# Who issues the small transfers of the dilated heads: GpSimd's queue or ScalarE's

## The chip, the core and the metric

The kernel runs on one core of one Trainium2 chip. TensorE (PE) multiplies, VectorE (DVE) and ScalarE (ACT) evict and compute, GpSimd (POOL) adds, and SyncE (SP) issues most transfers. The metric is the device time of one execution in microseconds; less is better.

## The reference, cut to what matters

The program is a two-layer encoder over two sequences of 512 tokens, all in fp32. Layer A has eight heads of dilated window attention; each head joins three groups of dilation 1, 4 and 16 by the log-sum-exp of their scores:

```python
s = jnp.where(valid[None, :, :, None], s + bias[None, None, None], NEG)
m = jnp.max(s, axis=-1, keepdims=True)
p = jnp.exp(s - m)
l = jnp.sum(p, axis=-1, keepdims=True)
o = jnp.einsum('bnrhij,bnjrhe->bnirhe', (p / l).astype(v.dtype), vn)
lse = (m + jnp.log(l))[..., 0]
...
wts = jax.nn.softmax(jnp.stack(lses, 0), axis=0)
o = jnp.sum(wts[..., None] * jnp.stack(outs, 0).astype(F32), axis=0)
```

Before that stands the projection `z = h @ w_in`, with 1024 inputs; it is most of the work.

## The kernel before, in words

The change lies in the function `dilated`. The projection runs there as a Strassen-like scheme. A pair of weight columns takes seven products (`OPS`), a head has five pairs, so a head is 35 slots, numbered u = 0 to 34. In a slot TensorE makes one product (`product`, L307 to L315): 12 matmuls of 128x512 with the weights in a high and a low part. After the product come the attention matmuls of that slot: scores in slots 20 to 27 (`scores`, L961), transposes of the values (`turn_values`, L992) in slots 26 to 29, 33 and 35, transposes of the probabilities (`turn_probs`, L981) in slots 29 to 36, and the weighted values in slots 35 and 38. Slots from 35 on lie in the first slots of the next head.

Each engine has its own instruction list written out by slot. Nothing is scheduled dynamically; an engine waits at each semaphore in its order.

- ScalarE in slot u: eviction of product u-1 (`evict_act`, L815), the high split of the weights of slot u+4 (`op_split_hi`, L282), then attention: in slots 21 to 28 two exps of the scores (`exps`, L1053 and L1055), in slots 30 on the copy of turned probabilities (`move_probs`, L1073), in slots 27 and 31 one tiny exp (`weights`, L1060).
- VectorE in slot u: addition of product u-1 (`evict_dve`, L824), the low split of slot u+4 (`op_split_lo`, L286), then the scores' bias and maximum (`softmax_in`, L1143 to L1149), the copy of turned values (`move_values`, L1187), in slots 27 and 31 the join of the groups (`join`, L1156 to L1172), in slots 30 and 34 the scaling of the first group's probabilities (`scale_natural`, L1179).
- GpSimd: four sums for each pair (`weight_sum`, n = 1 to 4, at L261, L265, L269, L273). n = 1 and 2 wait for loads, and n = 3 waits for the low split of the pair's first product. The loads of a pair's A22 and A21 wait for the low split of the fourth product of the pair ahead of it.

Group 1 has its tokens in natural order over partitions, groups 2 and 3 in residue order. So maxima and sums of group 1 have to change partitions before the join, and its factors afterwards. For each head and sequence that is four small transfers through memory, each behind a semaphore: `stats_out` (`stat_mem` from `nat`, 4 KB in pieces of 8 bytes), `stats_in` (`both` from `stat_mem`), `factors_out` (`fac_mem` from `fac`, 2 KB) and `factors_in` (`fac_nat` from `fac_mem`). Sequence 1 is worked first, then sequence 0. GpSimd issues all four, between its sums.

Of the kernel before, what the change touches and what calls it, by code (L numbers as in the profile page):

```python
# [28 lines left out]
P = 128  # L29
# [5 lines left out]
NT = TOK // P  # L35
# [8 lines left out]
RES = 4  # L44
# [70 lines left out]
def build(nc, A):  # L115
    with ExitStack() as top:
# [710 lines left out]
        def dilated(qkv, work, h_hi, h_lo, y_stored, ended):  # L827
# [7 lines left out]
            with ExitStack() as st:  # L835
                q0, k0 = qkv[:, 0, :], qkv[:, 1, :]
                x = [work[:, s * 8 * 2 * P:(s + 1) * 8 * 2 * P].rearrange("p (t k) -> p t k", t=8) for s in range(NS)]
                v = work[:, 4096:4096 + NG * NT * HD].rearrange("p (g t e) -> p g t e", g=NG, t=NT)
# [3 lines left out]
                nat = [sb(f"nat{s}", [P, RES, 2], stack=st) for s in range(NS)]  # L842
                both = [sb(f"both{s}", [P, 2, RES, 2], stack=st) for s in range(NS)]
                top_, inv = (sb(n, [P, RES], stack=st) for n in ("top", "inv"))
                down, part = (sb(n, [P, 2, RES], stack=st) for n in ("down", "part"))
                fac = [sb(f"fac{s}", [P, 2, RES], stack=st) for s in range(NS)]
                fac_nat = [sb(f"fac_nat{s}", [P, RES], stack=st) for s in range(NS)]
                stat_mem = [scratch(f"stat_mem{s}", (SEQ, 2)) for s in range(NS)]
# [16 lines left out]
                def ordinal(h, s):  # L865
                    return NS * h + 1 - s
# [36 lines left out]
                @block.gpsimd  # L903
                def _(pool):

                    nc.clear_and_free_semaphores(ended)

                    def stats_out(h, s):
                        pool.wait_ge(exp_done, NT * h + TPS * (1 - s) + TPS)
                        pool.dma_start(stat_mem[s].rearrange("(b p) v -> p b v", p=P), nat[s][:]).then_inc(stat_out, 16)  # L910

                    def stats_in(h, s):
                        pool.wait_ge(stat_out, 16 * ordinal(h, s) + 16)
                        pool.dma_start(both[s][:, 0, :, :], stat_mem[s].rearrange("(i r) v -> i r v", r=RES))\
                            .then_inc(stat_in, 16)

                    def factors_out(h, s):
                        pool.wait_ge(fac_done, ordinal(h, s) + 1)
                        pool.dma_start(fac_mem[s].rearrange("(i r) -> i r", r=RES), fac[s][:, 0, :]).then_inc(fac_out, 16)

                    def factors_in(h, s):
                        pool.wait_ge(fac_out, 16 * ordinal(h, s) + 16)
                        pool.dma_start(fac_nat[s][:], fac_mem[s].rearrange("(b p) -> p b", p=P)).then_inc(fac_in, 16)

                    def next_slopes(h):

                        pool.wait_ge(max_done, NT * h + NT)
                        pool.tensor_tensor(bias.rearrange("p r k -> p (r k)"), bias.rearrange("p r k -> p (r k)"),
                                           half_col[:].to_broadcast([P, 8 * P]), ALU.mult).then_inc(bias_ready, 1)

                    def head(h):
                        j = PAIRS_HEAD * h
                        for p in range(2 if h == 0 else 1, PAIRS_HEAD - 1):
                            for n in range(1, 5):
                                weight_sum(pool, j + p, n)
                        weight_sum(pool, j + 4, 1)
                        weight_sum(pool, j + 4, 2)
                        stats_out(h, 1)
                        weight_sum(pool, j + 4, 3)
                        stats_in(h, 1)  # L940
                        weight_sum(pool, j + 4, 4)
                        factors_out(h, 1)
                        factors_in(h, 1)
                        stats_out(h, 0)
                        stats_in(h, 0)
                        weight_sum(pool, j + 5, 1)
                        weight_sum(pool, j + 5, 2)
                        factors_out(h, 0)
                        weight_sum(pool, j + 5, 3)
                        weight_sum(pool, j + 5, 4)  # L950
                        factors_in(h, 0)
                        next_slopes(h)
                    for h in range(H8):
                        head(h)
                    for m in range(1, MEM_HEADS):
                        for n in range(1, 5):
                            weight_sum(pool, PAIRS_HEAD * H8 + m, n)
# [91 lines left out]
                def _(act):  # L1049
                    def exps(h, n):  # L1050
# [4 lines left out]
                        act.activation(x[s][:, TPS + t, :], x[s][:, TPS + t, :], ACT.Exp, bias=both[s][:, 1, t, 0:1],  # L1055
                                       accum_out=both[s][:, 1, t, 1:2]).then_inc(exp_done, 1)

                    def weights(h, s):
                        act.wait_ge(down_done, ordinal(h, s) + 1)
                        act.activation(down[:], down[:], ACT.Exp).then_inc(weight_done, 1)  # L1060
# [42 lines left out]
                    def attention(h, u):  # L1103
                        if SC < u <= SC + 8:
                            exps(h, u - SC - 1)
                        if u - 1 in TURN:
                            move_probs(h, TURN[u - 1])
                        if u in (27, 31):
                            weights(h, 1 if u == 27 else 0)

                    def head(h, before, start, slots):
                        gating = slots < SLOTS_HEAD
# [1609 lines left out]
```

## Time and profile before

| | before |
|---|---|
| median of 3 runs | 2139.26 us (2137.62 to 2141.16) |
| the profiled execution | 2149.78 us, span 2148.0 us |
| TensorE busy | 2070.1 us, 96% of the span |
| VectorE, ScalarE, GpSimd busy | 53%, 37%, 18% |
| mean granted clock of TensorE | 0.987 |

The span runs from the first to the last instruction of one profiled execution. Issuing of transfers and waiting are not counted as busy. The dilated heads take about 87 to 1047 us of it.

### The profile page before, as it was taken

The page shows a single profiled execution, that of the slowest core. Times are in us where ns is not written, and L with a number is a line of the kernel's source. Part 1 is how long each engine was busy: PE and PEld are TensorE (multiplying, and loading weights), DVE is VectorE, ACT ScalarE, POOL GpSimd, SP SyncE. Part 2 cuts the span into 40 slices and gives each one's busy share as a digit, 9 for nine tenths or more (in the row PEclk, how much of TensorE's full clock was granted, in tenths as well). Part 3 has the DMA queues.
Part 4 walks back from the last instruction along what each step waited for, and adds up shares of the span by engine and source line. Part 5 has one row for each costly group of instructions (what it writes and reads, how often), then busy time and mean ns, then how long its engine had stood idle before and what let it go on. Part 6 is the DMA issues. An engine that isn't in the chain of part 4 may idle for free. (4 is left out here: it accounts for less than half of the span.)

```text
span 2148.0 us, 28360 instructions
## 1 busy us (share of the span) xinstructions
PE 2070.1 (96%) x10045; PEld 1672.3 (78%) x10045; DVE 1137.6 (53%) x2011; ACT 800.6 (37%) x1456; POOL 393.7 (18%) x329
## 2 busy tenths in 40 slices
PE   7899999999999999999999899899999999999998
PEld 5678788787888788787887677687888788867786
DVE  7655464636455464636444422586878784334222
ACT  5443343434343343434334411445354543224210
POOL 2323232322223232322210011300101010000020
PEclk9999999999999999999999999899999999999998
DMA  7222212121122112221314421311111111512422
GB/s 241 65 64 61 58 50 73 51 67 49 59 64 63 55 49 73 54 64 49 123 46 156 157 59 49 104 30 30 50 31 48 35 43 40 152 58 91 137 60 97
DMA packets 208838, 155.91 MB, mean 73 GB/s; under 512 B 8379, under 2 KB 196101, under 8 KB 208134
## 3 DMA queue, kind: packets, MB, share of 16 engines
q1 hardware_dynamic: 204386, 149.25, 22.7%
q0 software_dynamic: 3584, 4.48, 1.0%
q10 hardware_dynamic: 804, 1.33, 0.2%
q8 instruction: 39, 0.64, 0.1%
q14 instruction: 25, 0.20, 0.0%
HBM read 130.56 MB, written 24.48 MB: 72 GB/s over the span
## 5 line engine op out<-in xcount | busy, mean ns | idle before, releaser
L286 DVE TENSOR_TENSOR w_lo<-w_raw,w_hi 128x512 fp32r<-128x512 f32 x303 | 278.2, 919 | 349.3 <-ACT w_hi L282 348.6
L210 PE MATMUL z_ps<-b_parts,w_hi 128*128 128x512 f32 x704 | 285.5, 406 | 5.4 <-ACT g_gate L220 1.8
L212 PE MATMUL z_ps<-b_parts,w_lo 128*128 128x512 f32 x704 | 279.5, 397 | 0.0
L211 PE MATMUL z_ps<-b_parts,w_hi 128*128 128x512 f32 x704 | 279.4, 397 | 0.0
L282 ACT ACTIVATE w_hi<-w_raw 128x512 fp32r<-128x512 f32 x308 | 192.7, 626 | 225.7 <-PE z_ps L315 105.4
L313 PE MATMUL z_ps<-ah_hi,w_hi 128*128 128x512 f32 x608 | 246.2, 405 | 5.9 <-ACT qkv L815 4.5
L315 PE MATMUL z_ps<-ah_hi,w_lo 128*128 128x512 f32 x608 | 241.2, 397 | 0.0
L314 PE MATMUL z_ps<-ah_lo,w_hi 128*128 128x512 f32 x608 | 240.8, 396 | 0.0
L210 PEld LDWEIGHTS z_ps<-b_parts,w_hi 128*128 128x128 f32 x704 | 133.6, 190 | 40.2 <-issue 7.7
L212 PEld LDWEIGHTS z_ps<-b_parts,w_lo 128*128 128x128 f32 x704 | 133.5, 190 | 31.7
L211 PEld LDWEIGHTS z_ps<-b_parts,w_hi 128*128 128x128 f32 x704 | 133.8, 190 | 29.9 <-issue 0.5
L195 DVE TENSOR_TENSOR w_lo<-w_raw,w_hi 128x1024 fp32r<-128x1024 f32 (+1 forms) x49 | 79.5, 1623 | 130.1 <-ACT w_hi L191 129.9
L313 PE MATMUL t_ps<-ah_hi,w_hi 128*128 128x512 f32 x352 | 142.8, 406 | 2.2 <-ACT qkv L815 2.2
L313 PEld LDWEIGHTS z_ps<-ah_hi,w_hi 128*128 128x128 f32 x608 | 115.3, 190 | 31.5 <-ACT qkv L815 4.9
L314 PE MATMUL t_ps<-ah_lo,w_hi 128*128 128x512 f32 x352 | 138.8, 394 | 0.0
L315 PE MATMUL t_ps<-ah_hi,w_lo 128*128 128x512 f32 x352 | 138.7, 394 | 0.0
L315 PEld LDWEIGHTS z_ps<-ah_hi,w_lo 128*128 128x128 f32 x608 | 115.0, 189 | 26.7
L314 PEld LDWEIGHTS z_ps<-ah_lo,w_hi 128*128 128x128 f32 x608 | 115.2, 189 | 24.1
L815 ACT ACTIVATE qkv<-z_ps 128x512 f32<-128x512 f32 (+2 forms) x132 | 65.4, 514 | 153.4 <-PE z_ps L315 152.4
L261 POOL TENSOR_TENSOR w_raw<-w_raw 128x512 f32<-128x512 f32 x44 | 58.7, 1333 | 322.6 <-DMA w_raw<-in_a_win 305.9
L313 PE MATMUL s_ps<-ah_hi,w_hi 128*128 128x512 f32 x272 | 110.7, 407 | 0.0
L314 PE MATMUL s_ps<-ah_lo,w_hi 128*128 128x512 f32 x272 | 107.5, 395 | 0.0
(410 smaller groups left out, 3826.5 us busy)
## 6 DMA issues: line engine op xcount, KB each, us to landing
w_raw<-in_a_win SPq DMA_DIRECT2D x220, 256.0 KB, 3.0
w_raw<-in_b_win SPq DMA_DIRECT2D x33, 512.0 KB, 4.0
y_scratch<-y SPq DMA_DIRECT2D x16, 512.0 KB, 2.7
w_raw<-in_a_wout SPq DMA_DIRECT2D x8, 768.0 KB, 5.5
w_raw<-in_b_wout SPq DMA_DIRECT2D x8, 768.0 KB, 5.7
xt_scratch<-xb SPq DMA_DIRECT2D x1, 4096.0 KB, 12.1
y_scratch<-g_gate SPq DMA_DIRECT2D x8, 512.0 KB, 3.8
b_wkv<-in_b_wmem SPq DMA_DIRECT2D x8, 512.0 KB, 6.3
```

Source lines behind the costliest of these rows:

```text
L195: dve.tensor_tensor(w_lo[slot][:, 0:nk, :], w_raw[slot][:, 0:nk, :], w_hi[slot][:, 0:nk, :].bitcast(F32), ALU.subtract).then_inc(lo_done, 1)
L210: pe.matmul(z_ps[s][:, 0:width], w_hi[slot][:, k, :], hi[k][:, tok], start=(k == 0), stop=False)
L211: pe.matmul(z_ps[s][:, 0:width], w_hi[slot][:, k, :], lo[k][:, tok], start=False, stop=False)
L212: mm = pe.matmul(z_ps[s][:, 0:width], w_lo[slot][:, k, :], hi[k][:, tok], start=False, stop=(k == nk - 1))
L261: pool.tensor_tensor(raw["X"], raw["A21"], raw["A22"], ALU.add).then_inc(s_sum, 1)
L282: act.activation(op_ring(w_hi, u), op_raw[i], ACT.Copy).then_inc(hi_op, 1)
L286: eng.tensor_tensor(op_ring(w_lo, u), op_raw[i], op_ring(w_hi, u).bitcast(F32), ALU.subtract).then_inc(lo_op, 1)
L313: pe.matmul(out, a_hi[:, k, :], h_hi[:, i, k, :], start=first, stop=False, skip_group_check=True)
L314: pe.matmul(out, a_hi[:, k, :], h_lo[:, i, k, :], start=False, stop=False, skip_group_check=True)
L315: mm = pe.matmul(out, a_lo[:, k, :], h_hi[:, i, k, :], start=False, stop=(k == 3), skip_group_check=True)
L815: part = act.activation(o, b, func)
```

## The change

The four functions that issue the small transfers move from GpSimd's list to ScalarE's. ScalarE calls them at the end of fixed slots: `stats_out` in 24 and 28 (sequence 1, sequence 0), `stats_in` in 25 and 29, `factors_out` in 28 and 32, `factors_in` in 29 and 33. The semaphores and the data are the same. GpSimd keeps the sums and `next_slopes`.

```diff
@@ gpsimd, head(h)
-                        weight_sum(pool, j + 4, 1)
-                        weight_sum(pool, j + 4, 2)
-                        stats_out(h, 1)
-                        weight_sum(pool, j + 4, 3)
-                        stats_in(h, 1)
-                        weight_sum(pool, j + 4, 4)
-                        factors_out(h, 1)
-                        factors_in(h, 1)
-                        stats_out(h, 0)
-                        stats_in(h, 0)
-                        weight_sum(pool, j + 5, 1)
-                        weight_sum(pool, j + 5, 2)
-                        factors_out(h, 0)
-                        weight_sum(pool, j + 5, 3)
-                        weight_sum(pool, j + 5, 4)
-                        factors_in(h, 0)
+                        for p in (4, 5):
+                            for n in range(1, 5):
+                                weight_sum(pool, j + p, n)
                         next_slopes(h)
@@ scalar
+                    def stats_out(h, s):
+                        act.wait_ge(exp_done, NT * h + TPS * (1 - s) + TPS)
+                        act.dma_start(stat_mem[s].rearrange("(b p) v -> p b v", p=P), nat[s][:]).then_inc(stat_out, 16)
+
+                    def stats_in(h, s):
+                        act.wait_ge(stat_out, 16 * ordinal(h, s) + 16)
+                        act.dma_start(both[s][:, 0, :, :], stat_mem[s].rearrange("(i r) v -> i r v", r=RES))\
+                            .then_inc(stat_in, 16)
+
+                    def factors_out(h, s):
+                        act.wait_ge(fac_done, ordinal(h, s) + 1)
+                        act.dma_start(fac_mem[s].rearrange("(i r) -> i r", r=RES), fac[s][:, 0, :]).then_inc(fac_out, 16)
+
+                    def factors_in(h, s):
+                        act.wait_ge(fac_out, 16 * ordinal(h, s) + 16)
+                        act.dma_start(fac_nat[s][:], fac_mem[s].rearrange("(b p) -> p b", p=P)).then_inc(fac_in, 16)
@@ scalar, attention(h, u), at its end
+                        if u in (24, 28):
+                            stats_out(h, 1 if u == 24 else 0)
+                        if u in (25, 29):
+                            stats_in(h, 1 if u == 25 else 0)
+                        if u in (28, 32):
+                            factors_out(h, 1 if u == 28 else 0)
+                        if u in (29, 33):
+                            factors_in(h, 1 if u == 29 else 0)
```

What this does to the order of instructions is shown at three places. First ScalarE in slots 24 to 26 of a head, before; `w_hi` from `w_raw` is the high split, `work` from `work` an exp:

```order
L1053 ACTIVATE work,nat1<-work,nat1 128x256
L1055 ACTIVATE work,both1<-work,both1 128x256
L280 ISA
L86 REGISTER_ALU
L282 ACTIVATE w_hi0<-w_raw0 128x512
L1052 REGISTER_ALU
L1053 ACTIVATE work,nat0<-work,nat0 128x256
L1055 ACTIVATE work,both0<-work,both0 128x256
L280 REGISTER_ALU
L86 REGISTER_ALU
L282 ACTIVATE w_hi1<-w_raw1 128x512
```

The same place in the changed kernel, from the end of slot 24:

```order
L1030 DMA stat_mem1<-nat1 128x4x2
L280 ISA
L86 REGISTER_ALU
L282 ACTIVATE w_hi0<-w_raw0 128x512
L1022 REGISTER_ALU
L1023 ACTIVATE work,nat0<-work,nat0 128x256
L1025 ACTIVATE work,both0<-work,both0 128x256
L1033 ISA
L1034 DMA both1<-stat_mem1 128x8
L280 REGISTER_ALU
L86 REGISTER_ALU
L282 ACTIVATE w_hi1<-w_raw1 128x512
```

One transfer now stands between the exps of slot 24 and the split of slot 25, and one, behind a wait for the first to land, between the exps of slot 25 and the split of slot 26. Second, ScalarE from the end of slot 28 to slot 30 in the changed kernel; before, the same rows stood there without the four DMAs and the ISA row ahead of one of them:

```order
L1025 ACTIVATE work,both0<-work,both0 128x256
L1030 DMA stat_mem0<-nat0 128x4x2
L1039 DMA fac_mem1<-fac1 128x4
L1081 REGISTER_ALU
L813 REGISTER_ALU
L815 ACTIVATE qkv<-s_ps 128x512
L282 ACTIVATE w_hi0<-w_raw0 128x512
L1033 ISA
L1034 DMA both0<-stat_mem0 128x8
L1043 DMA fac_nat1<-fac_mem1 128x4x1
L813 REGISTER_ALU
L815 ACTIVATE qkv<-t_ps 128x512
```

Two transfers now stand ahead of the eviction of product 28, and two ahead of that of product 29. Third, GpSimd from the second sum of a head's last pair to the sums of the pair after it, before (L261, L265, L269 and L273 are n = 1 to 4):

```order
L265 TENSOR_TENSOR w_raw1<-w_raw0 128x512
L910 DMA stat_mem1<-nat1 128x4x2
L269 TENSOR_TENSOR w_raw0<-w_raw0,w_raw1 128x512
L914 DMA both1<-stat_mem1 128x8
L273 TENSOR_TENSOR w_raw1<-w_raw0,w_raw1 128x512
L919 DMA fac_mem1<-fac1 128x4
L923 DMA fac_nat1<-fac_mem1 128x4x1
L910 DMA stat_mem0<-nat0 128x4x2
L914 DMA both0<-stat_mem0 128x8
L261 TENSOR_TENSOR w_raw0<-w_raw1 128x512
L265 TENSOR_TENSOR w_raw1<-w_raw0 128x512
L919 DMA fac_mem0<-fac0 128x4
```

And in the changed kernel:

```order
L265 TENSOR_TENSOR w_raw1<-w_raw0 128x512
L269 TENSOR_TENSOR w_raw0<-w_raw0,w_raw1 128x512
L273 TENSOR_TENSOR w_raw1<-w_raw0,w_raw1 128x512
L261 TENSOR_TENSOR w_raw0<-w_raw1 128x512
L265 TENSOR_TENSOR w_raw1<-w_raw0 128x512
L269 TENSOR_TENSOR w_raw0<-w_raw0,w_raw1 128x512
L273 TENSOR_TENSOR w_raw1<-w_raw0,w_raw1 128x512
L911 TENSOR_TENSOR work<-work,half_col 128x1024
```

The sums now follow each other with only their own waits between them, so each may run earlier than before.

## Rows read from the trace of the kernel before

**Rows 1.** The page, part 1: busy time, share and instructions of each engine

```profile
PE 2070.1 (96%) x10045; PEld 1672.3 (78%) x10045; DVE 1137.6 (53%) x2011; ACT 800.6 (37%) x1456; POOL 393.7 (18%) x329
```

**Rows 2.** Timeline of PE: start, length; slot 35 of heads 0, 3, 4, 7

```profile
183.18 1.89 PE L1014 MATMUL o_ps<-work 128*128 128x256 f32 x8
...
546.85 1.89 PE L1014 MATMUL o_ps<-work 128*128 128x256 f32 x8
...
666.06 1.89 PE L1014 MATMUL o_ps<-work 128*128 128x256 f32 x8
...
1029.46 1.89 PE L1014 MATMUL o_ps<-work 128*128 128x256 f32 x8
```

**Rows 3.** Waits of PE over the span: total, times, longest us

```profile
PE s_ps L972 <- DVE mx L1145: 9.8, 12, 1.3
...
PE v_ps L1001 <- DVE work L1187: 3.5, 7, 0.6
```

**Rows 4.** Timelines of DVE and POOL, slot 25 of heads 0, 3 and 4

```profile
143.53 2.56 DVE L286 TENSOR_TENSOR w_lo<-w_raw,w_hi 128x512 fp32r<-128x512 f32 x1 [1.03 <-ACT w_hi L282]
...
507.02 2.60 DVE L286 TENSOR_TENSOR w_lo<-w_raw,w_hi 128x512 fp32r<-128x512 f32 x1 [0.96 <-ACT w_hi L282]
...
628.46 0.69 DVE L286 TENSOR_TENSOR w_lo<-w_raw,w_hi 128x512 fp32r<-128x512 f32 x1 [0.96 <-ACT w_hi L282]
...
506.91 0.81 POOL L910 DMA_DIRECT2D stat_mem<-nat  x1 [10.87 <-ACT work L1055]
507.75 1.31 POOL L269 TENSOR_TENSOR w_raw<-w_raw 128x512 f32<-128x512 f32 x1
```

**Rows 5.** Timeline of ACT, head 4, slots 25 and 28 to 30

```profile
627.82 0.61 ACT L282 ACTIVATE w_hi<-w_raw 128x512 fp32r<-128x512 f32 x1
...
642.78 0.18 ACT L1055 ACTIVATION_READ_ACCUMULATOR work<-work,both 128x1 f32 x1
643.26 0.60 ACT L815 ACTIVATE qkv<-s_ps 128x512 f32<-128x512 f32 x1 [0.30 <-PE v_ps L1001]
...
646.98 0.59 ACT L1073 ACTIVATE work<-t_ps 128x512 f32<-128x512 f32 x1
```

**Rows 6.** Timeline of DVE, head 4, slots 27 to 29

```profile
635.21 0.69 DVE L286 TENSOR_TENSOR w_lo<-w_raw,w_hi 128x512 fp32r<-128x512 f32 x1
...
640.16 0.68 DVE L286 TENSOR_TENSOR w_lo<-w_raw,w_hi 128x512 fp32r<-128x512 f32 x1
...
641.76 0.68 DVE L1187 COPY work<-v_ps 128x512 f32<-128x512 f32 x1
...
645.02 0.68 DVE L1187 COPY work<-v_ps 128x512 f32<-128x512 f32 x1
```

**Rows 7.** Timeline of PE, head 4, ends of slots 28, 29 and 30

```profile
642.49 0.66 PE L1001 MATMUL v_ps<-ident,qkv 128*128 128x128 f32 x4
...
645.76 0.66 PE L1001 MATMUL v_ps<-ident,qkv 128*128 128x128 f32 x4
...
649.49 0.60 PE L989 MATMUL t_ps<-ident,work 128*128 128x128 f32 x4
```

**Rows 8.** Line L910: issue, ns, min/median/max; then issue to landing

```profile
L910 POOL DMA_DIRECT2D stat_mem<-nat x16: 762/788/925, 143.3 to 1006.7; - x16
...
DMA to landing us min/median/max: 3.3/4.1/5.1
```

**Rows 9.** Timeline of ACT in the prologue; then a DMA issue of SP

```profile
50.49 0.33 ACTq L627 DMA_DIRECT2D k_scratch<-y  x1
50.87 0.63 ACT L282 ACTIVATE w_hi<-w_raw 128x512 fp32r<-128x512 f32 x1 [0.40 <-ACT y L625]
...
ident<-in_c_ident SPq DMA_DIRECT2D x1, 64.0 KB, 1.9
```

**Rows 10.** Timelines of DVE and POOL, an earlier pair of head 4

```profile
589.54 0.68 DVE L286 TENSOR_TENSOR w_lo<-w_raw,w_hi 128x512 fp32r<-128x512 f32 x1
...
594.43 1.29 POOL L261 TENSOR_TENSOR w_raw<-w_raw 128x512 f32<-128x512 f32 x1 [9.30 <-DMA w_raw<-in_a_win]
```

More of the change, by code:

```diff
@@ L906, in _ @@
                     nc.clear_and_free_semaphores(ended)
[L908 to L923, printed above, removed]
                     def next_slopes(h):
```

## The prediction

> **What bounds the kernel now.** The page's busy times come first: TensorE is busy for 2070 of 2148 us, no other engine for more than 1138 [rows 1]. So only what makes TensorE wait counts, and a change on the other engines is worth what it puts into or takes out of those waits. Next comes TensorE's timeline, read at the same instruction of each head. From slot 35 of head 0 to that of head 7 it takes 1029.46 - 183.18 = 846.28 us for seven heads. One of them, from head 3's to head 4's, takes 666.06 - 546.85 = 119.21 us; the other six take (846.28 - 119.21)/6 = 121.18 us each [rows 2]. Nothing in the program makes head 4 different, and it is 1.97 us shorter. The waits of TensorE name the place: 9.8 us for the maximum ahead of the next scores and 3.5 us for copies of turned values, both VectorE's, in slots 21 to 29 [rows 3].
>
> VectorE's timeline in slot 25 shows what head 4 lacks. The low split there takes 2.60 us in head 3 and 0.69 us in head 4. In head 3 it starts 0.11 us after GpSimd began to issue the transfer of the statistics. It ends at 509.62, which is 0.56 us after the end of GpSimd's sum that follows this transfer (507.75 + 1.31 = 509.06); in head 4 it got through at once [rows 4]. The long form stands in slot 25 of seven heads, the first of them head 0 with 2.56 us, and not in head 4. I read it as VectorE being held out until GpSimd's transfer and sum are both done, with a near tie deciding who comes first.
>
> By the page "SBUF — State Buffer" of the Trainium skill (who interferes with whom), VectorE and GpSimd share one port pair under an exclusive lock, and who starts first holds it for a whole instruction. The trace agrees with the exclusion (2.60 against 0.69 us).
>
> **What the change removes.** The transfer ahead of sum n = 3 goes. This sum then starts right behind the low split of slot 24, and n = 4 follows 1.4 us later, so they run beside the maxima of slot 24 and end before the low split of slot 25, which the change puts back by 0.4 us. The 2.6 us form should go. It costs 1.97 us a head. The profiled execution has it in seven of eight heads, 13.8 us. It is 10.5 us above the median of the runs shown (2149.78 against 2139.26), and those runs differ by 3.5 us, about two such stalls; seven of eight is near the most there can be. For the median I take six heads: 6 x 1.97 = 11.8 us gained. The bounds are four and eight heads, 7.9 and 15.8 us.
>
> **What it adds, read in head 4**, the one without the stall.
>
> First, the price of an issue on ScalarE. In the prologue a split that follows an issue waits 0.40 us from the end of the eviction ahead of it, 0.33 us of which are the issue itself [rows 9]. I take 0.40 us for one, 0.75 us for two in a row. GpSimd's issue of the same transfer takes 0.79 us and is the upper bound [rows 8]; below 0.2 us I see no reason to go.
>
> Step A: slots 24 and 25, two issues, 0.80 us. In slots 24 to 27 the engines hand one thing round: high split, low split, maximum, exps, next high split. At 627.82 the split starts as the exps end [rows 5], so ScalarE has no gap there and an issue moves all that follows. The wait in `stats_in` should cost nothing: ScalarE returns 3.7 us after its issue, and GpSimd's transfers landed after 3.3 to 5.1 us, 4.1 at the median, of which about half a microsecond is its longer issue [rows 8]. A landing as late as 5.1 us costs 1.4 us more. VectorE's low splits at 635.21 and 640.16 come later by 0.80 us.
>
> Step B: the new neighbour of the low split at 640.16. The loads of the next pair wait for the low split of slot 27 (635.21). In an earlier pair the same split ended at 590.22 and sum n = 1 started at 594.43, 4.2 us later [rows 10]. From its end at 635.90, before any shift, n = 1 would start at 640.1; the low split of slot 28 starts at 640.16 [rows 6], and both move together with step A. Before, GpSimd was behind its transfers then and came to this sum only near 649 us. Now the 1.29 us sum comes just ahead of the split. By rows 4 VectorE ends 0.56 us after such a sum: 640.1 + 1.29 + 0.56 = 641.95 in place of 640.84, so 1.1 us. Bounds 0 and 1.3 us.
>
> The maximum of slot 28 and the copy of the values follow. The copy ends at 642.44 and TensorE wants it at 642.49 [rows 6, 7], so A + B = 1.9 us reach TensorE there, less 0.05.
>
> Step C: the two issues at the end of slot 28. ScalarE's exps end at 642.96 and its eviction starts at 643.26, waiting for TensorE [rows 5]. With 0.75 us between them it starts 0.45 us after that, and passes it to the split, the low split and the copy that ends at 645.70, wanted at 645.76 [rows 6, 7]. So 0.45 us more.
>
> Step D: in slot 29 `stats_in` for sequence 0 has to wait: its transfer is issued only about 1.9 us before. What is queued behind it is the eviction of product 29, the split of slot 34 and the copy of turned probabilities, for which TensorE waits at the end of slot 30 (649.49, moved to 651.8). The issue moves to 644.9. With the median landing of 4.1 us it is 649.0, two issues make 649.75, and eviction, split and copy at 0.6 each [rows 5] make 651.55: in time. With 5.1 us it is 0.7 us too late. I take 0, bounds 0 and 0.7. The transfers from slot 32 on stand before gaps of about 2 us in ScalarE's list and cost nothing; so does GpSimd's relief, since no one waited for its sums.
>
> By the page "DMA: Bandwidth & Descriptors" (specifications) first bytes come after about 0.6 us from ScalarE's queue and 1 us from GpSimd's; no row here has a transfer of pieces that small from ScalarE. By it steps A and D would have 0.4 us more room, and the sum stays.
>
> **The sum.** 0.80 + 1.1 + 0.45 - 0.05 = 2.3 us in each of eight heads, 18.4 us lost; 11.8 gained; +6.6 us. Against the profiled execution's own seven stalls it is +4.6 us. On the median: 2139.3 + 6.6 = 2146 us, 0.3% slower. About 0.2%, 4.3 us, is what a measurement tells from no change.
>
> **The rivals.**
>
> No new collision (step B is 0, because the loads land earlier or later than in the quiet pairs, or the split wins the tie): 8 x 1.2 - 11.8 = -2 us, 2137 us. For it speaks that the margin is under 0.1 us; against it that the split, the four scalings ahead of it and the sum together cover almost 2 us. Chance 0.18.
>
> Faster, by one mechanism: GpSimd's issuing is what holds VectorE up, and an issue on ScalarE costs its list 0.2 us or less. Then C vanishes and A is 0.4 us or less; with B at 0 that is 8 x 0.35 - 13.8 = -11 us, 2128 us. The point that decides is the issue's price: at 0.40 us without step B the two sides already come near a tie. Against it stands the 0.40 us of rows 9. Chance 0.15. The skill's rule, on that SBUF page (the "DVE blocks DMA" box), is to issue from ScalarE's or SyncE's queue to escape the lock, and by it alone the result would be this one.
>
> Dearer issues: 512 pieces of 8 bytes take as long to issue on ScalarE as on GpSimd, 0.79 us [rows 8], or late landings hold ScalarE in slots 25 and 29. Then A is 1.6, C about 1.25, D 0.7: 4.6 us with B, 8 x 4.6 - 11.8 = +25 us, 2164 us. Chance 0.17.
>
> The change moves nothing that TensorE sees, since its steps fall into gaps that I read wrongly: 2139 us. Chance 0.05.
>
> **How the numbers follow.** The forecast has 0.45 and by itself goes from 2141 to 2152 us (four to eight stalls gained, an issue of 0.35 to 0.45 us). Of it 0.08 fall below +0.2%. Slower: 0.37 + 0.17 = 0.54. Same: 0.08 + 0.05 + 0.15 of the first rival = 0.28. Faster: 0.15 + 0.03 = 0.18. The range goes into the second and third rivals until a tenth is left at each end: 2133 to 2163 us.
>
> **What would show it.** In the trace of the changed kernel: no low split over 2 us in slot 25; ScalarE's split of slot 25 about 0.40 us behind the exps; a low split of about 1.8 us in slot 28 with a sum just ahead of it; TensorE waiting for the copies of turned values in slots 28 and 29, 1.9 and 0.4 us; ScalarE waiting 2 us in slot 29 for the statistics to land. The period from head to head should be near 121.5 us, and alike for all heads. An issue well over 0.4 us, or a low split in slot 28 at 0.69 us, makes the prediction wrong, upwards or downwards.

## The result and the profile after

The changed kernel takes 2147.8 us (median of 6 runs, 2146.2 to 2153.6) against 2138.5 us before (median of 6, 2137.6 to 2141.2). The ratio is 1.0046, with a 95% interval from 1.0033 to 1.0059: it is slower, by a little more than what can be told from no change. The forecast was 2146 us.

One thing looks odd at once. The profiled execution took 2147.75 us here, which is the median; the profiled execution of before took 2149.78 us, 11 us above its median. So the two traces alone would say that nothing was lost. What follows has to explain both.

The page of the changed kernel, parts 1 (answering [rows 1]); GpSimd has 64 instructions and 42 us less, VectorE 32 us less:

```profile
span 2145.8 us, 28374 instructions
...
PE 2070.5 (96%) x10045; PEld 1670.7 (78%) x10045; DVE 1105.1 (52%) x2011; ACT 802.2 (37%) x1456; POOL 352.1 (16%) x265
```

The waits of TensorE in the dilated heads (140 to 1032 us), total, times and longest. They answer to [rows 3]; the wait for the maxima has all but gone (9.8 to 1.7 us) and that for the turned values has nearly tripled:

```profile
PE v_ps L971 <- DVE work L1183: 10.0, 19, 0.7
PE s_ps L942 <- DVE mx L1141: 1.7, 6, 0.3
```

Timeline of TensorE at slot 35 of heads 0, 3, 4 and 7, answering to [rows 2]:

```profile
181.47 1.89 PE L984 MATMUL o_ps<-work 128*128 128x256 f32 x8
...
544.24 1.89 PE L984 MATMUL o_ps<-work 128*128 128x256 f32 x8
...
664.89 1.89 PE L984 MATMUL o_ps<-work 128*128 128x256 f32 x8
...
1028.31 1.89 PE L984 MATMUL o_ps<-work 128*128 128x256 f32 x8
```

Seven heads take 846.84 us, 120.98 us each; the shortest period is 120.65 us, among others this one from head 3 to head 4, the longest 121.51. Before, head 4 took 119.21 and the others 121.18 us.

Timelines of VectorE and GpSimd in head 4, slots 24 to 29. They answer to [rows 4, 6]: the low splits of slots 24, 25, 28 and 29, then the four sums with the scaling in between:

```profile
622.37 0.69 DVE L286 TENSOR_TENSOR w_lo<-w_raw,w_hi 128x512 fp32r<-128x512 f32 x1 [2.22 <-ACT w_hi L282]
...
626.44 0.69 DVE L286 TENSOR_TENSOR w_lo<-w_raw,w_hi 128x512 fp32r<-128x512 f32 x1 [1.66 <-ACT w_hi L282]
...
638.09 0.68 DVE L286 TENSOR_TENSOR w_lo<-w_raw,w_hi 128x512 fp32r<-128x512 f32 x1
...
643.24 0.69 DVE L286 TENSOR_TENSOR w_lo<-w_raw,w_hi 128x512 fp32r<-128x512 f32 x1 [2.87 <-ACT w_hi L282]
...
623.14 1.29 POOL L269 TENSOR_TENSOR w_raw<-w_raw 128x512 f32<-128x512 f32 x1 [8.38 <-DVE w_lo L286]
624.57 1.28 POOL L273 TENSOR_TENSOR w_raw<-w_raw 128x512 f32<-128x512 f32 x1
637.97 1.96 POOL L261 TENSOR_TENSOR w_raw<-w_raw 128x512 f32<-128x512 f32 x1 [12.11 <-DMA w_raw<-in_a_win]
```

No low split of slot 25 is long in any head. At 638 us the sum and the low split of slot 28 meet within 0.12 us, and here the sum is the one held up (1.96 in place of 1.29 us), in this and all other heads.

Timeline of ScalarE in head 4, slots 24 to 29 (ACTq rows are issues of transfers), answering to [rows 5]:

```profile
625.00 0.19 ACT L1025 ACTIVATION_READ_ACCUMULATOR work<-work,both 128x1 f32 x1
625.21 0.38 ACTq L1030 DMA_DIRECT2D stat_mem<-nat  x1
625.77 0.63 ACT L282 ACTIVATE w_hi<-w_raw 128x512 fp32r<-128x512 f32 x1 [0.59 <-ACT work L1025]
628.16 0.51 ACT L1023 ACTIVATE work<-work,nat 128x256 f32<-128x256 f32 x1 [1.75 <-DVE both L1145]
628.25 0.34 ACTq L1034 DMA_DIRECT2D both<-stat_mem  x1
...
629.07 0.19 ACT L1025 ACTIVATION_READ_ACCUMULATOR work<-work,both 128x1 f32 x1
629.16 0.62 ACT L282 ACTIVATE w_hi<-w_raw 128x512 fp32r<-128x512 f32 x1
...
640.71 0.19 ACT L1025 ACTIVATION_READ_ACCUMULATOR work<-work,both 128x1 f32 x1
640.93 0.37 ACTq L1030 DMA_DIRECT2D stat_mem<-nat  x1
641.33 0.52 ACTq L1039 DMA_DIRECT2D fac_mem<-fac  x1
642.09 0.60 ACT L815 ACTIVATE qkv<-s_ps 128x512 f32<-128x512 f32 x1 [1.19 <-PE v_ps L971]
642.59 0.62 ACT L282 ACTIVATE w_hi<-w_raw 128x512 fp32r<-128x512 f32 x1
643.74 0.34 ACTq L1034 DMA_DIRECT2D both<-stat_mem  x1
644.12 0.46 ACTq L1043 DMA_DIRECT2D fac_nat<-fac_mem  x1
644.68 0.60 ACT L815 ACTIVATE qkv<-t_ps 128x512 f32<-128x512 f32 x1 [1.47 <-DMA fac_mem<-fac]
```

Read it by which issues leave ScalarE idle. `stats_out` waits for ScalarE's own exps. It is issued 0.02 us after their end, and the next split starts 0.59 us after it. `stats_in` in slot 25 waits for nothing of ScalarE's own; it is issued at 628.25 while the exps run, and the split follows them without a gap. In slot 28 the pair stands again behind a wait for the exps, and the eviction starts 1.19 us after their end, where it was 0.30 us [rows 5].

The landing of the statistics matters too. The low splits of slots 25 and 26 are 3.37 us apart in heads 2 to 5, and 3.84 to 4.38 us in heads 0, 1, 6 and 7, 2.7 us more in all. ScalarE's high split of slot 26 in head 7:

```profile
992.56 0.63 ACT L282 ACTIVATE w_hi<-w_raw 128x512 fp32r<-128x512 f32 x1 [0.91 <-DMA stat_mem<-nat]
```

From the low split of slot 29 to slot 35, on the other hand, it is 21.65 us in heads 1 to 7, as in the kernel before. So nothing that changed behind slot 29 costs anything in this kernel.

### The profile page after: what moved, and what is told of

Same layout as the page of the kernel before. It is cut to its first block and busy times, and to the rows that moved or that the text cites. A ratio compares the mean times of both kernels' runs of the same rounds, so it can differ in the third digit from the quotient of the medians.

```text
span 2145.8 us, 28374 instructions
## 1 busy us (share of the span) xinstructions
PE 2070.5 (96%) x10045; PEld 1670.7 (78%) x10045; DVE 1105.1 (52%) x2011; ACT 802.2 (37%) x1456; POOL 352.1 (16%) x265
## 5 line engine op out<-in xcount | busy, mean ns | idle before, releaser
L286 DVE TENSOR_TENSOR w_lo<-w_raw,w_hi 128x512 fp32r<-128x512 f32 x303 | 243.9, 805 | 382.4 <-ACT w_hi L282 381.8
L261 POOL TENSOR_TENSOR w_raw<-w_raw 128x512 f32<-128x512 f32 x44 | 62.8, 1426 | 450.1 <-DMA w_raw<-in_a_win 438.1
```

The lines of the kernel that those rows point to most:

```text
L261: pool.tensor_tensor(raw["X"], raw["A21"], raw["A22"], ALU.add).then_inc(s_sum, 1)
L286: eng.tensor_tensor(op_ring(w_lo, u), op_raw[i], op_ring(w_hi, u).bitcast(F32), ALU.subtract).then_inc(lo_op, 1)
```

## The experiments

Theory 1, formed on these rows: the 2 us stall of VectorE in slot 25 is a near tie, and the profiled execution of before had drawn it badly in seven heads where the usual execution draws far fewer; the change costs 1.7 us a head by what ScalarE issues in slots 24 and 28. Theory 2: the stall is always there, and the first profile was longer for another cause. Medians of before below are those of the runs beside each group of kernels; they lie at 2140.2, 2143.5 and 2141.7 us. `pool_sums_gated` below, which has no such tie, had 2126.7 and 2126.4 us beside the last two, 0.3 us apart where the kernel before is 1.8 us apart. So a ratio very likely carries the draw of ties in the kernel before with it, up to 0.2% from group to group, and the argument rests on the periods of the heads.

**The kernel before, again** (`before_again`, no edit).

> The kernel before, unchanged, for a second profile. Theory 1 (the stalled low split of slot 25 is a tie that falls differently in each execution, and the usual execution has one or two such heads): the median stays near 2138.5 us, and the profiled execution is 2136.0 us plus 1.97 us for each head whose low split in slot 25 is over 2 us, whatever their number. Theory 2 (every execution has seven such heads, and the first profile was about 10 us longer for another cause): seven long splits again in a profile of whatever time.

Measured: 2141.4 us, ratio 1.000 (0.9987 to 1.0012), runs from 2134.6 to 2145.7 us; the profiled one took 2145.66 us. VectorE's and GpSimd's timelines in slot 25 of head 1 and then of head 2:

```profile
265.49 0.69 DVE L286 TENSOR_TENSOR w_lo<-w_raw,w_hi 128x512 fp32r<-128x512 f32 x1 [0.95 <-ACT w_hi L282]
...
265.38 0.81 POOL L910 DMA_DIRECT2D stat_mem<-nat  x1 [10.88 <-ACT work L1055]
266.21 1.31 POOL L269 TENSOR_TENSOR w_raw<-w_raw 128x512 f32<-128x512 f32 x1
...
384.57 2.58 DVE L286 TENSOR_TENSOR w_lo<-w_raw,w_hi 128x512 fp32r<-128x512 f32 x1 [0.96 <-ACT w_hi L282]
...
384.46 0.81 POOL L910 DMA_DIRECT2D stat_mem<-nat  x1 [10.88 <-ACT work L1055]
385.29 1.30 POOL L269 TENSOR_TENSOR w_raw<-w_raw 128x512 f32<-128x512 f32 x1
```

The starts stand in the same order and at the same distances, 0.11 and 0.83 us behind the transfer's issue, and yet one split takes 0.69 and the other 2.58 us. Four heads have the long form (0, 2, 5, 6), against seven in the first profile. Periods with it are 120.96 to 121.31 us, without it 119.02 to 119.24. So theory 2 falls: the count differs from execution to execution. Theory 1's price holds for the heads (2.0 us each), less well for the whole: 2145.66 - 4 x 1.97 = 2137.8, where the first profile gives 2149.78 - 7 x 1.97 = 2136.0. By these two a median of 2138.5 us has about one such stall (0.4 to 1.3), and the medians of the later groups up to three or four. This is an estimate from two executions, and it is a rough one: what follows slot 35 of head 7, where nothing was changed, takes 1118.5 us in the first profile and 1119.8 in this one, and 1114.2 to 1120.0 over all thirteen profiles.

**GpSimd's sums ahead of its transfers** (`pool_sums_first`).

```diff
                         weight_sum(pool, j + 4, 2)
-                        stats_out(h, 1)
                         weight_sum(pool, j + 4, 3)
-                        stats_in(h, 1)
                         weight_sum(pool, j + 4, 4)
+                        stats_out(h, 1)
+                        stats_in(h, 1)
```

> The kernel before, with GpSimd's sums n = 3 and 4 of the last pair ahead of the transfers instead of between them, so that no sum follows the first transfer. Theory 1: no long low split in slot 25 in any head, and little to gain, since the usual execution has one or two: 2135 to 2137 us, ratio to before 0.998 to 1.000, all head periods near 119.2 us. Theory 2: seven stalls of 1.97 us go, 13.8 us: about 2125 us, ratio 0.9935. If GpSimd's transfer alone holds VectorE up, without a sum behind it, the split is about 1.3 us in some heads and the periods are near 119.8.

Measured: 2132.0 us, ratio 0.9961 (0.9947 to 0.9975), 3 to 5 us below what theory 1 said. The ratio lies between the two theories (0.998 to 1.000 and 0.9935), so the time does not decide between them; `before_again` does. VectorE's and GpSimd's timelines in slot 25 of head 3:

```profile
499.66 0.69 DVE L286 TENSOR_TENSOR w_lo<-w_raw,w_hi 128x512 fp32r<-128x512 f32 x1 [0.95 <-ACT w_hi L282]
...
498.49 1.29 POOL L273 TENSOR_TENSOR w_raw<-w_raw 128x512 f32<-128x512 f32 x1
499.72 0.81 POOL L910 DMA_DIRECT2D stat_mem<-nat  x1
```

The sums are over when the low split starts, and it takes 0.69 us in this and all other heads, GpSimd's issue beside it. It now starts 0.06 us ahead of that issue, not 0.11 us behind, so this run does not tell whether the transfer by itself could have held VectorE up. It shows that the order of GpSimd's own work is enough to end the stall. Periods are 119.1 to 119.2 us in four heads and 118.1 in two (118.7 in one). In the short ones the low split of slot 22 is 0.69 us (1.3 in the one of 118.7), in the others 1.6 to 1.8 us: a second place where a sum (n = 2) and a low split meet. It was in the kernel before as well (1.5 to 1.8 us in heads 1 to 7), and its absence in three heads is 2.7 to 2.9 us of the additional gain. With that added back, the profiled execution here, 2130.95 us with no stall in slot 25, gives a third estimate for the kernel before without stalls: 2133.9 us, by which the 2138.5 us have 2.3.

**Both meetings taken away** (`pool_sums_gated`, run twice): as `pool_sums_first`, and the sum n = 2 waits for the low split of slot 22.

```diff
                         weight_sum(pool, j + 4, 1)
+                        pool.wait_ge(lo_op, OPS * (j + 4) - 1)
                         weight_sum(pool, j + 4, 2)
```

> As pool_sums_first, and the sum n = 2 of a head's last pair also waits for the low split of slot 22, beside which it starts in most heads (1.8 in place of 0.69 us). Theory: that split is 0.69 us in all heads, periods near 118.1 us as in the two heads of pool_sums_first where the two did not meet, 2127 us, ratio to before 0.994. Rival (TensorE's own work bounds those slots): periods stay at 119.1 us and the ratio at 0.996.

> pool_sums_gated once more, beside the ScalarE version on the same chip: periods of 118.1 us in all heads, ratio to before 0.991, the same in each execution within 3 us, since no tie is left in it.

Measured: 2126.7 us, ratio 0.9911 (0.9888 to 0.9934); the second time 2126.4 us, 0.9932 (0.9912 to 0.9952). All seven periods are 118.07 to 118.11 us, and the view of TensorE's waits between 140 and 1032 us has no row left. Timelines in slot 22 of head 4: VectorE's low split, then GpSimd's sum n = 2 behind it:

```profile
604.98 0.69 DVE L286 TENSOR_TENSOR w_lo<-w_raw,w_hi 128x512 fp32r<-128x512 f32 x1 [2.22 <-ACT w_hi L282]
...
605.75 1.29 POOL L265 TENSOR_TENSOR w_raw<-w_raw 128x512 f32<-128x512 f32 x1 [1.91 <-DVE w_lo L286]
```

**The issues in ScalarE's idle stretches** (`act_gaps`; the exps stand at their old place).

```diff
+                        if u in (25, 29):
+                            stats_out(h, 1 if u == 25 else 0)
+                        if u == 26:
+                            stats_in(h, 1)
+                        if u == 28:
+                            factors_out(h, 1)
+                        if u == 29:
+                            factors_in(h, 1)
                         if SC < u <= SC + 8:
                             exps(h, u - SC - 1)
...
-                        if u in (24, 28):
-                            stats_out(h, 1 if u == 24 else 0)
-                        if u in (25, 29):
-                            stats_in(h, 1 if u == 25 else 0)
```

`stats_in` of sequence 0 goes to the end of slot 30; the factors of sequence 0 stay in 32 and 33.

> The changed kernel, with all issues of ScalarE set into its idle stretches: the statistics out in slots 25 and 29 behind the high split, in at slots 26 and 30, the factors out ahead of the exps of slot 28. Theory 1 (what ScalarE's issues delay costs 1.7 us a head, 0.6 in slot 24 and 1.2 in slot 28, and no stall of VectorE is left): all of it returns, 2136 us, ratio to before 0.999, periods near 119.2 us. Rival (the loss is in the data's later arrival or in GpSimd's earlier sums, not in the issues): still 2145 us or more, ratio 1.003 or more.

Measured: 2140.8 us, ratio 1.0005 (0.9994 to 1.0016): the loss is gone, but the time came out above the expectation, by 5 us, or by 3 us if the ratio is taken. The low splits of slots 24 to 27 are 3.37 us apart as in the undisturbed heads of before. The mean period is 119.71 us (118.9 to 120.0), not the 119.2 of an undisturbed head. What is left stands in slot 29: the sum n = 2 of the next pair now starts just ahead of the low split there, which takes 1.3 to 1.55 us in every head. The next two experiments show that place by itself.

**Only the issues of slot 28 moved** (`late_pair_moved`): as `act_gaps`, but `stats_out` and `stats_in` of sequence 1 stay in slots 24 and 25.

> The changed kernel with only the two issues at the end of slot 28 moved into idle stretches (statistics of sequence 0 out to slot 29, in to slot 30, factors of sequence 1 out ahead of the exps of slot 28); those of slots 24 and 25 stay. Theory 1: slot 28 costs 1.2 of 1.7 us a head, so 2147.8 - 8 x 1.1 = 2139 us, ratio to before 1.0005, periods near 119.8 us. If slots 24 and 25 carry the price as my prediction had it (0.8 us a head): 2142 to 2143 us. If waiting for the landing in slot 29 carries it: 2145 us or more.

Measured: 2147.6 us, ratio 1.0040 (1.0026 to 1.0054): nothing gained, against theory 1. The timelines of head 4 in slots 28 and 29, VectorE's low splits and GpSimd's sums, say why:

```profile
636.73 0.69 DVE L286 TENSOR_TENSOR w_lo<-w_raw,w_hi 128x512 fp32r<-128x512 f32 x1
...
640.99 1.54 DVE L286 TENSOR_TENSOR w_lo<-w_raw,w_hi 128x512 fp32r<-128x512 f32 x1 [1.98 <-ACT w_hi L282]
...
636.52 2.05 POOL L261 TENSOR_TENSOR w_raw<-w_raw 128x512 f32<-128x512 f32 x1 [12.03 <-DMA w_raw<-in_a_win]
640.68 1.29 POOL L265 TENSOR_TENSOR w_raw<-w_raw 128x512 f32<-128x512 f32 x1 [2.12 <-DMA w_raw<-in_a_win]
```

The split of slot 29 comes 4.26 us behind that of slot 28 (640.99 - 636.73), in the changed kernel 5.15 us (643.24 - 638.09). So the 0.9 us of the two issues are back, as theory 1 had it. But the split now starts 0.31 us behind the start of the sum n = 2. It ends at 642.53, 0.56 us after the sum (640.68 + 1.29 = 641.97): the same 0.56 us as in [rows 4]. It takes 1.54 us in place of 0.69 (1.30 to 1.58 in the other heads), and that gives the 0.9 us back. The mean period is 120.81 us, against 120.98 in the changed kernel, and TensorE waits 9.2 us for turned values against 10.0. If this reading holds, keeping that sum away from slot 29 must bring 0.7 to 0.9 us a head.

**The meeting of slot 29 taken away** (`late_pair_gated`): as `late_pair_moved`, and GpSimd waits for the factors to have landed before it starts the sums of that pair.

```diff
+                            if p == 5:
+                                pool.wait_ge(fac_in, 16 * ordinal(h, 1) + 16)
```

> As late_pair_moved (issues of slot 28 in idle stretches), and GpSimd waits with the sums of the next pair until the factors of sequence 1 have landed, so that they no longer meet the low splits of slots 28 and 29. Theory (late_pair_moved gained nothing because a sum then fell on the low split of slot 29, 0.85 us, in place of the 0.9 us of the issues): that split is 0.69 us, head periods fall from 120.6 to about 119.8 us, ratio to before 0.999 to 1.001. Rival (something else in slots 28 and 29 holds TensorE): 120.6 us and ratio 1.004 as without the gate.

Measured: 2142.4 us, ratio 0.9989 (0.9975 to 1.0003). The same place in VectorE's timeline:

```profile
637.42 0.68 DVE L286 TENSOR_TENSOR w_lo<-w_raw,w_hi 128x512 fp32r<-128x512 f32 x1
...
641.67 0.69 DVE L286 TENSOR_TENSOR w_lo<-w_raw,w_hi 128x512 fp32r<-128x512 f32 x1 [1.98 <-ACT w_hi L282]
```

The distance is the same as in the run before it (4.25 us), the low split of slot 29 takes 0.69 us in all eight heads, and the mean period falls from 120.81 to 120.09 us. TensorE's waits for turned values fall from 9.2 to 4.0 us. The median is 5.2 us below that of the run before it, the periods make 0.72 x 8 = 5.8. So the issues of slot 28 cost what theory 1 said, and a meeting had taken the place of their cost.

**The same gate with all of ScalarE's issues moved** (`act_gaps_gated`): `act_gaps` with those two lines.

> As act_gaps (all of ScalarE's issues in idle stretches), and GpSimd waits with the next pair's sums until the factors of sequence 1 have landed. Theory (the 0.6 us by which act_gaps' periods of 119.8 us exceed 119.2 are the sum that falls on the low split of slot 29, 1.5 in place of 0.69 us): that split is 0.69 us and periods are 119.0 to 119.2 us, ratio to before 0.996 to 0.998. Rival (the later arrival of the statistics and factors costs it): 119.8 us as before the gate.

Measured: 2137.0 us, ratio 0.9983 (0.9972 to 0.9994), the low split of slot 29 0.69 us in all heads. The periods are 118.75 to 120.27 us, 119.62 at the mean; 119.0 to 119.2 was expected. The gate held the place, but most of the gain did not come: 119.62 us against 119.71 without the gate. The time went to the next slots. From the low split of slot 29 to slot 35 it is 21.65 us in an undisturbed head. Without the gate it is 22.3 to 22.5 us, for the long split of slot 29; with it, 22.0 to 22.8 us in heads 1 to 7. There the gated sum n = 1 runs beside VectorE's four scalings of slot 30, which take 3.1 to 3.3 us in place of 1.13. The next experiment shows more of that place.

**And the meeting of slot 22 taken away too** (`act_gaps_both`): `act_gaps_gated` and the gate of `pool_sums_gated`.

> As act_gaps_gated, and the sum n = 2 of a head's last pair waits for the low split of slot 22, as in pool_sums_gated. Theory (with the meetings of sums and low splits gone, it is the same to TensorE who issues the small transfers, if the issues lie in idle stretches): periods near 118.1 us, ratio to before 0.990 to 0.993, within 2 us of pool_sums_gated. Rival (ScalarE's issues cost something that the sums hid): periods of 118.6 us or more.

Measured: 2131.2 us, ratio 0.9961 (0.9945 to 0.9977), mean period 118.47 us. Beside it, on the same chip, `pool_sums_gated_2` had 2126.4 us and 118.10. So the theory missed, by 5 us in place of 2: with both meetings gone, this kernel is still dearer, by 0.4 us a head. The timelines show where: VectorE in slots 30 and 31 of head 2, GpSimd in slot 30 of head 2, and VectorE in slot 30 of head 4:

```profile
400.69 3.32 DVE L1184 TENSOR_SCALAR work<-work,fac_nat 128x256 f32<-128x256 f32 x4
...
404.72 1.28 DVE L1163 TENSOR_TENSOR down<-top,both 128x8 f32<-128x8 f32 x1
...
407.48 1.81 DVE L1168 TENSOR_TENSOR inv<-part 128x4 f32<-128x4 f32 x1
...
400.74 1.29 POOL L261 TENSOR_TENSOR w_raw<-w_raw 128x512 f32<-128x512 f32 x1 [19.94 <-DMA fac_nat<-fac_mem]
...
638.67 1.56 DVE L1184 TENSOR_SCALAR work<-work,fac_nat 128x256 f32<-128x256 f32 x4
```

The instructions of 128x8 and 128x4 are two of the small joins of sequence 0's statistics. They take 1.28 and 1.81 us in all eight heads, and 0.17 and 0.16 us in all eight of `pool_sums_gated_2`. One of GpSimd's long instructions runs beside each, the sum n = 3 beside the first and the slopes (L911) beside the second. The statistics are not late: the joins start right behind the low split of slot 31. That sum waits for the same split. Where GpSimd issues, it stands behind `factors_out`, which waits for the join; where ScalarE issues, it starts with the join. So the slow joins stand in every kernel with ScalarE's issues, the changed one too, and cost nothing there by themselves (21.65 us from slot 29 to slot 35).

Here they cost nothing in heads 4 and 6 either: the scalings of slot 30 take 1.56 us in these, and the periods are 118.08 and 118.09. In heads 1, 2, 3, 5 and 7 the gated sum starts 3.7 to 4.2 us behind the low split of slot 29, in those two 2.3 us. In the five the scalings take 3.0 to 3.3 us, and it is 0.3 to 0.8 us more from slot 29 to slot 35. That is all of the 0.4 us at the mean. Scalings of 2.5 to 3.7 us alone cost nothing in `pool_sums_gated_2`. So it takes both, slow scalings and slow joins, and what brings them is where GpSimd's sums fall, not the issues themselves. This is read from the heads of one profile each; no edit separates the two.

**One more issue, bare** (`extra_bare`). The changed kernel, and a second transfer of 4 KB that nobody reads, directly behind `stats_out` in slot 24.

```diff
+                    def extra(n):
+                        need(act, spare, 16 * n)
+                        act.dma_start(spare_mem.rearrange("(b p) v -> p b v", p=P),
+                                      ones[:, 0:8].rearrange("p (b v) -> p b v", v=2)).then_inc(spare, 16)
...
+                        if u == 24:
+                            extra(h)
```

> The changed kernel plus one more small transfer a head on ScalarE (4 KB of ones in pieces of 8 bytes to a scratch tensor that nobody reads), directly behind the statistics out in slot 24, where ScalarE has run dry. Theory (an issue costs its whole length only where the engine is drained, as behind a wait for its own exps): the low split of slot 25 comes 0.38 us later, about 4.45 in place of 4.07 us behind that of slot 24, and the kernel takes 2 to 3 us more, ratio to before 1.0055. Rival (the price in slot 24 is the wait for the exps, not the issue): no change.

Measured: 2154.2 us, ratio to the kernel before 1.0042 (1.0025 to 1.0058). The median is 6.4 us above that of the changed kernel, but the ratio is no larger than its 1.0046, so the time alone does not show the cost; the heads do. ScalarE's timeline in slots 24 and 25 of head 4:

```profile
628.93 0.19 ACT L1027 ACTIVATION_READ_ACCUMULATOR work<-work,both 128x1 f32 x1
629.14 0.38 ACTq L1032 DMA_DIRECT2D stat_mem<-nat  x1
629.62 0.45 ACTq L1041 DMA_DIRECT2D spare_mem<-ones  x1
630.27 0.63 ACT L282 ACTIVATE w_hi<-w_raw 128x512 fp32r<-128x512 f32 x1 [1.16 <-POOL w_raw L273]
```

The gap ahead of the split is 1.16 us, 0.59 with one issue. The low split of slot 25 comes 4.63 us behind that of slot 24, where it is 4.07 in the changed kernel and 3.37 in an undisturbed head. One issue behind a wait for ScalarE's own work costs 0.70 us, and the second 0.56 us more, 0.11 more than the 0.45 us that its row shows. (The row names GpSimd's sum n = 4 as releaser. In the kernel before the same split starts 5 us ahead of that sum, so it does not need it.) The mean period is 121.50 us, 0.52 more than 120.98.

**One more issue, covered** (`extra_behind_exps`). The same transfer at the end of slot 26, where ScalarE's earlier instructions still run.

> The same extra transfer, but at the end of slot 26, behind running exps and with no wait for them. Theory: the issue is hidden behind the exps, the low splits of slots 26 and 27 stay 3.37 us apart, the time is that of the changed kernel (2147.8 us, ratio 1.0045). Rival (every issue delays ScalarE's list by 0.4 us, as in step A of the prediction): 3.75 us between the splits, 3 us more in all.

Measured: 2151.2 us, ratio 1.0029 (1.0014 to 1.0044): by the median 3.4 us above the changed kernel, by the ratio below it. The low splits of slots 26 and 27 stand 3.37 us apart in all heads, as undisturbed: the issue itself is free there. Yet the mean period is 121.30 us, 0.32 above that of the changed kernel. ScalarE's timeline in slot 25 of head 4 shows where that is:

```profile
631.49 0.34 ACTq L1036 DMA_DIRECT2D both<-stat_mem  x1
632.01 0.63 ACT L282 ACTIVATE w_hi<-w_raw 128x512 fp32r<-128x512 f32 x1 [0.65 <-DMA stat_mem<-nat]
```

`stats_in` had to wait for the statistics to land, and held the split by 0.65 us. By the low splits of slots 25 and 26 this delay is there in all eight heads, 3.84 to 4.46 us in place of 3.37, 6.1 us in all, against four heads and 2.7 us in the changed kernel (the rows name the landing in six and in two of them). The statistics land 4.1 us after their issue at the median here and 3.1 us there (2.8 to 4.7). The median landing of that transfer from ScalarE differs from run to run, 3.1 us in two, 3.5, 3.8 and 4.1 to 4.3 in others. It goes with no edit: in `extra_bare` it is 4.1 too. It may go with the group that was run together, 3.1 and 3.5, then 3.8 to 4.1, then 4.3, and the cause stays open. So this wait very likely belongs to the execution and not to the extra transfer.

## Why the prediction was right

The total was right, 2146 against 2147.8 us, and the direction. But it is a difference of two numbers that were both taken too large, and in its size the hit is luck. Its own sign of being wrong, a low split in slot 28 at 0.69 us, came true, and a cost that it had put too low took that term's place.

**What it removes.** The step was right: no low split of slot 25 is long in any head of the changed kernel. The size was very likely too large. Six stalled heads were taken, 11.8 us. `before_again` drew four in an execution well above its median, and by the three estimates above the 2138.5 us of the kernel before hold 0.4 to 2.3 of them, 1 to 5 us. The bounds, four to eight heads, do not hold that value. How many there were in the executions without a profile no run shows. The prediction knew that the profiled execution stood 10.5 us above the median, and took off only one of its seven stalls.

**Step A**, 0.80 us: 0.70 measured, but all of it in slot 24 (4.07 - 3.37). The issue in slot 25 has no wait on ScalarE's own work and is hidden behind running exps. But the wait for the landing, which the sum put at nothing, costs 0.5 to 1.0 us in four heads, 0.3 us a head at the mean.

**Step B**, 1.1 us: 0. The sum n = 1 came where it was forecast, 0.12 us ahead of the low split of slot 28, but it was the sum that was held up: it took 1.96 us and the split 0.68. The page "SBUF — State Buffer" of the Trainium skill (who interferes with whom) gives the port pair to the one that starts first. By the starts in the trace (0.12 us) it went the other way here. The bound of 0 held. That such a meeting costs this much when it goes the other way is shown in slot 29 by `late_pair_moved` and `late_pair_gated`, 0.72 us a head between them.

**Step C**, 0.45 us: 0.90, the term of the sum that was undersized. Two issues behind a wait for the exps take 0.37 and 0.52 us, and the low split of slot 29 comes 0.9 us later than it would (5.15 against 4.26). The prediction priced them from [rows 9], where one waits for nothing.

**Step D**, 0: right. In slot 29 of head 4 ScalarE stands idle for 1.47 us, 0.5 of it for the landing and the rest for the two issues, and up to 3.3 us in other heads. From slot 29 to slot 35 it is 21.65 us as before, so nothing of it reaches TensorE.

**The sum.** Measured by the heads, the cost is 120.98 - 119.2 = 1.8 us each, in place of 2.3; 0.70, 0.3 and 0.90 less the 0.05 make about that. Eight heads make 14.2 us, head 0 taken like the others. Less 1 to 5 us for the stalls of the kernel before, that is a loss of 9 to 13 us, and the medians differ by 9.3. What no period shows is the scatter of the rest of the program, up to 6 us between profiles. Beside other draws of the kernel before (2140.2 to 2143.5 us) the same 2147.8 us would have been a loss of 4 to 8. Against the first profile with its seven stalls the change should about break even (14.2 - 13.8), and the profiled executions, 2147.75 and 2149.78 us, are near each other. That answers the odd thing above. So the forecast came close because both terms, 18.4 and 11.8, were too large.

**The rivals.** "No new collision" came true in its premise, step B at 0, and still gave no 2137 us, since step C was dearer and the gain smaller. "Faster" asked for an issue at 0.2 us or less. (Its sum takes off the profile's seven stalls, 13.8 us, where the forecast takes 11.8; by the same gain it gives 2130 us.) That is half true: behind running exps it costs nothing, behind a wait for ScalarE's own work 0.56 to 0.70 us by the runs above, 0.90 for the two of slot 28, and the change puts two of its places there. The box "DVE blocks DMA" on the page "SBUF — State Buffer" of the Trainium skill is about a transfer of GpSimd's that VectorE holds up, and says to issue it from ScalarE's or SyncE's queue. Here it was VectorE's instruction that was held up. The long form did go with the change of queue, but it also went in `pool_sums_first` with GpSimd still issuing, at 2132.0 us. "Dearer issues" came true in part: the 512 pieces take 0.38 us to issue, not 0.79, but the landing was late in four heads.

The version that beats both kernels is `pool_sums_gated`: GpSimd issues, its sums first and kept out of slot 22, 2126.4 to 2126.7 us, a ratio of 0.991 to 0.993 to the kernel before.

## What to carry to other kernels

An issue of a transfer on a busy compute engine is free while the engine's earlier instructions still run; directly behind a wait for that engine's own result it cost its length and up to 0.3 us more here (0.70 us for a row of 0.38, 0.56 for a second of 0.45), for all that is queued behind it. Where VectorE and GpSimd meet within a few tenths of a microsecond, count the long form over all repeats and over more than one profiled execution before its price goes into a sum, and first try to order the two instructions: that took a few lines here and gained 0.7 to 0.9%, where moving the transfers lost. After each move look for the next meeting, since a shift of 0.9 us can bring one. And where the kernel before has such ties, its median moves with them (2138.5 to 2143.5 us here): compare the periods of the repeated part before a difference of medians is explained.

## What the runs showed of the hardware that was not expected

- The same distances give both outcomes. With the transfer's issue 0.11 us ahead of the low split and the sum 0.83 us behind the issue, the split takes 0.69 us in head 1 of `before_again` and 2.58 in head 2. Nor do the starts of a sum and a split decide it. In slot 22 of the kernel before (head 4) the split started 0.04 us behind the sum n = 2 and took 1.81 us, the sum 1.29. In slot 28 of the changed kernel it started 0.12 us behind the sum n = 1 and took 0.68 us, the sum 1.96. In slot 29 of `late_pair_moved` it started 0.31 us behind the sum n = 2 and took 1.54 us, the sum 1.29. What decides stays open.
- The kernel with both meetings removed scatters less: its runs lie between 2120.3 and 2129.5 us (6) and between 2125.1 and 2127.2 (4), those of the kernel before beside them between 2135.7 and 2152.7 (28, so more chances for a far one) and between 2134.1 and 2146.1 (19).
- ScalarE's sequencer issues a transfer while its activations run: the issue at 628.25 lies within the exps of 628.16 to 629.26.
- The same 512 pieces of 8 bytes take 0.38 us to issue on ScalarE and 0.79 on GpSimd [rows 8]. They land 3.1 to 4.3 us after the issue at the median from ScalarE, run by run, and 4.0 to 4.4 us from GpSimd (4.2 in `pool_sums_first`).
- Two-input instructions of 128x8 and 128x4 elements, 0.17 us elsewhere, take 1.28 and 1.81 us beside GpSimd's long ones, in all heads of every kernel here in which ScalarE issues. In the changed kernel this is hidden.
